# A conditioning projection with its operands swapped: the weights stream past a narrow stationary vector in four column groups, and the input is loaded first

**Trace summary.** The page is one execution under the profiler, slowest core; times in us unless marked ns, Lnnn a source line. Parts: engine busy times, 40 slices in busy tenths (PEclk is TensorE's granted clock), DMA queues, the critical chain, the costliest instruction groups (busy, mean ns, idle before and its releaser), DMA issues.

```text
span 3329.3 us, 46852 instructions
## 1 busy us (share of the span) xinstructions
PE 3156.6 (95%) x18860; PEld 3020.8 (91%) x18860; DVE 1599.6 (48%) x3031; ACT 679.9 (20%) x966; POOL 1.1 (0%) x9
## 2 busy tenths in 40 slices
PE   8999999999967999899899999899979999999995
PEld 8999999999967988898798897699879999999995
DVE  4233333333355954774494486475344433333445
ACT  2111111111123133123222312333122111111111
POOL 0000000000000000000000000000000000000000
PEclk8999999999989999999999999999989999999998
DMA  6321121121120122211212221232211111111111
GB/s 220 104 75 63 65 74 63 63 76 63 59 87 22 46 56 60 69 54 44 88 51 51 69 72 62 69 109 92 106 38 38 45 44 42 40 45 45 42 44 60
DMA packets 83139, 217.66 MB, mean 65 GB/s; under 512 B 28352, under 2 KB 28480, under 8 KB 82496
## 3 DMA queue, kind: packets, MB, share of 16 engines
q1 hardware_dynamic: 83000, 215.86, 20.1%
q10 hardware_dynamic: 8, 0.00, 0.0%
HBM read 184.03 MB, written 31.81 MB: 65 GB/s over the span
## 4 chain that ended last, share of the span: by engine, by line
PE 79%; DVE 14%; DVEq 3%; issue 2%; ACT 1%; DMA 0%; ACTq 0%; SPq 0%
PE slots L558 66%; DVE y L1106 8%; PE bank_x L620 3%; PE bank_x L741 2%; DVE w_lo L1101 1%; DVEq L1429 1%; PE bank_y L620 1%; PE bank_x L748 1%; PE bank_x L733 1%; PE bank_y L745 1%; PE bank_y L750 1%; DVE work L1143 1%; DVE work L1134 1%; DVEq L1158 1%; PE bank_y L723 1%
## 5 line engine op out<-in xcount | busy, mean ns | idle before, releaser
L558 PE MATMUL slots<-u_hi,w_hi 128*128 128x364 f32 (+1 forms) x4032 | 926.4, 338 | 61.0 <-DVE w_lo L1101 24.8
L558 PE MATMUL slots<-u_hi,w_lo 128*128 128x364 f32 (+1 forms) x4032 | 897.9, 331 | 0.0
L558 PE MATMUL slots<-u_lo,w_hi 128*128 128x364 f32 (+1 forms) x4032 | 895.3, 330 | 0.0
L558 PEld LDWEIGHTS slots<-u_hi,w_hi 128*128 128x128 f32 x4032 | 695.7, 190 | 90.2 <-issue 81.5
L558 PEld LDWEIGHTS slots<-u_hi,w_lo 128*128 128x128 f32 x4032 | 703.6, 190 | 9.0 <-issue 8.5
L558 PEld LDWEIGHTS slots<-u_lo,w_hi 128*128 128x128 f32 x4032 | 704.9, 190 | 0.0
L1101 DVE TENSOR_TENSOR w_lo<-w_raw,w_hi 128x1024 fp32r<-128x1024 f32 x220 | 268.5, 1221 | 483.4 <-ACT w_hi L838 482.4
L838 ACT ACTIVATE w_hi<-w_raw 128x1024 fp32r<-128x1024 f32 x220 | 231.5, 1052 | 810.5 <-PE slots L558 803.6
L1106 DVE SCALAR_TENSOR_TENSOR y<-glu,dw_cur,y 128x1024 f32 (+1 forms) x240 | 307.6, 1282 | 10.6 <-issue 1.4
L1106 DVE SCALAR_TENSOR_TENSOR x<-slots,m_g,x 128x728 f32<-128x728 f32 x368 | 257.8, 743 | 0.0
L1199 DVE TENSOR_TENSOR work<-work,slots 128x1092 f32<-128x1092 f32 x44 | 56.9, 1293 | 402.2 <-PE slots L558 401.8
(11 more groups left out here) (219 smaller groups left out, 2064.1 us busy)
## 6 DMA issues: line engine op xcount, KB each, us to landing
w_raw<-w_units_dram SPq DMA_DIRECT2D x220, 512.0 KB, 3.6
ada<-ada_units_dram SPq DMA_DIRECT2D x72, 512.0 KB, 4.3
st<-state_dram SPq DMA_DIRECT2D x32, 257.0 KB, 3.7
C_s_out<-st SPq DMA_DIRECT2D x32, 257.0 KB, 4.4
x_keep<-x SPq DMA_DIRECT2D x1, 4368.0 KB, 12.7
ga_keep<-th SPq DMA_DIRECT2D x8, 546.0 KB, 5.9
gb_keep<-th SPq DMA_DIRECT2D x8, 546.0 KB, 5.9
th<-gb_keep SPq DMA_DIRECT2D x8, 546.0 KB, 4.8
```

The lines of the kernel that those rows point to most:

```text
L558: last = pe.matmul(slots[:, s, g, 0:b - a], w_of(w), r[:, k, a:b], start=(k == 0 and q == 0), stop=(k == K - 1 and q == 2))
```

**Timings so far.**

| | us |
|---|---|
| median of the runs shown (3) | 3332.73 (3329.67 to 3335.37) |
| the profiled execution: its own time | 3331.09 |
| the profiled execution: span from first to last instruction | 3329.3 |
| PE busy | 3156.6 (95%) |
| DVE busy | 1599.6 (48%) |
| ACT busy | 679.9 (20%) |

**Computes.**

```python
mod = silu(c) @ w_ada + b_ada            # c: 9 x 1024, w_ada: 1024 x 9216
sh1, sc1, g1, sh2, sc2, g2, sh3, sc3, g3 = split(mod, 9)
h = rmsnorm(x, norm_ffn1) * (1 + sc1) + sh1
x = x + 0.5 * g1 * swiglu(h, w1_gate, w1_up, w1_down)
...                                       # mixer with sh2, sc2, g2; FFN2 with sh3, sc3, g3; a last norm
```

**Change tried.**

`modulate` replaces `modulate_tile`. A batch is now eight float32 matmuls. For each of the eight slices k of the 1024 inputs, the vectors (padded with zeros to 32 columns, `cs_wide`) are stationary in column group k mod 4 of the array, and the four weight tiles of the batch stream past as 512 moving columns. Each column group writes its own 32 partitions of `bank_x`, so the bank ends with four partial sums. ACT copies the bank to SBUF (`ada_copy`), and `fold_up` turns it around and adds the four parts: four float32 matmuls with the copied 128 x 128 block stationary and a 128 x 9 matrix of zeros and ones moving, into `bank_y`. DVE adds the bias from there as before. `ada_evac` for an early batch is called inside the norm, and an early batch holds two tiles of sh1 and the two matching tiles of sc1.

```diff
+            def modulate():
+                early = batch.turn is None and batch.n < EARLY_ADA
+                i = batch.n % 2 if early else 0
+                if batch.turn is not None or batch.n:
+                    pe.wait_ge(ada_copied, batch())
+                pe.wait_ge(ada_in[i], ...)
                 for k in range(KT):
-                    last = pe.matmul(b[:, 16 * j:16 * j + NV], ada[:, j, k * P:(k + 1) * P], cs[:, k, :],
-                                     start=(k == 0), stop=(k == KT - 1))
+                    q = 32 * (k % 4)
+                    last = pe.matmul(bank_x[q:q + 32, :], cs_wide[:, k, :], ada_bufs[i][:, :, k * P:(k + 1) * P],
+                                     start=(k < 4), stop=(k >= 4))
                 last.then_inc(ada_used, 1)
+            def fold_up():
+                if folds.turn is not None or folds.n:
+                    pe.wait_ge(ada_free, folds())
+                pe.wait_ge(ada_copied, folds(1))
                 for j in range(AB):
+                    last = pe.matmul(bank_y[:, 16 * j:16 * j + NV], ada_sum[:, j * P:(j + 1) * P], fold[:], start=True, stop=True)
+                last.then_inc(ada_folded, 1)
 # PE, before FFN1
+            reduce_features(ss, sq_added, KT)
+            for n in range(EARLY_ADA):
+                modulate()
+                fold_up()
 # PE, inside FFN1: (unit number, after k)
+                at = {(1, 5): (modulate,), (2, 1): (fold_up,), (2, 2): (modulate,), (2, 6): (fold_up,), (2, 7): (modulate,),
+                      (3, 3): (fold_up,), (3, 4): (modulate,), (3, 7): (fold_up,)} if ada_too else {}
 # PE, in each of the ten turns
-                            modulate_tile("x", j)
+                        if ada_too and j == 0:
+                            modulate()
+                        if ada_too and j == 2:
+                            fold_up()
 # ACT
+            def ada_copy():
+                act.wait_ge(ada_used, batch(1))
+                act.activation(ada_sum[:], bank_x[:], ACT.Copy).then_inc(ada_copied, 1)
+            def early_copies(k):
+                for _ in range({0: 2, 1: 1, 3: 1, 7: 1}.get(k, 0)):
+                    ada_copy()
...
+            norm(0, before_tile=early_copies)
 # DVE, before scaled(k) of the first norm
+            def early_mods(k):
+                if k % 2 == 0:
+                    ada_evac()
...
```

More of the change, by code:

```diff
@@ L240, in trunk @@
         w_in = [sem(f"w_in{i}") for i in range(2)]
-        ada_in = [sem(f"ada_in{i}") for i in range(AB)]
+        ada_in = [sem(f"ada_in{i}") for i in range(2)]
         w_split, unit_done, part_done = sem("w_split"), sem("unit_done"), sem("part_done")
@@ L334, in load_unit @@
                 unit.add()
[L336 to L343, removed]
-            def load_ada():
-                for j in range(AB):
-                    load_ada_tile(j)
+            def load_ada():
+                if batch.turn is None and batch.n < EARLY_ADA:
+                    n, i = batch.n, batch.n % 2
+                    if n >= 2:
+                        sp.wait_ge(ada_used, n - 1)
+                    for j in range(AB):
+                        tile = 2 * n + j if j < 2 else KT + 2 * n + j - 2
+                        sp.dma_start(ada_bufs[i][:, j, :], t_in["ada_units"][tile]).then_inc(ada_in[i], 16)
+                else:
+                    sp.wait_ge(ada_used, batch())
+                    for j in range(AB):
+                        n = batch() * AB + j
+                        src = t_in["ada_units"][n] if batch.turn is None else t_in["ada_units"][bass.ds(n, 1)].rearrange("o p n -> p (o n)")
+                        sp.dma_start(ada[:, j, :], src).then_inc(ada_in[0], 16)
+                batch.add()
             sp.dma_start(cs[:], t_in["c"]).then_inc(c_in, 16)
-            load_ada()
             for dst, name in ((b_ada, "b_ada"), (b_in, "b_in"), (vecs, "vecs"), (w_dw, "w_dw")):
@@ L363, in _ @@
             load_unit()
+            load_ada()
+            load_ada()
+            load_ada()
             load_unit()
-            for _ in range(4):
+            load_unit()
+            load_ada()
+            load_unit()
+            load_ada()
+            load_unit()
+            load_ada()
+            with repeat(sp, FG - 1, (unit, 6), (batch, 1)):
                 load_ada()
-                if unit.n < 4:
-                    load_unit()
-            with repeat(sp, FG - 1, (unit, 6), (batch, 1)):
                 for n in range(6):
                     load_unit()
[L372 to L375, removed]
             load_unit()
@@ L540, in _ @@
         def _(pe):
-            jobs, batch = Jobs(), Tally()
+            jobs, batch, folds = Jobs(), Tally(), Tally()
             hid = Tally()
@@ L639, in ffn, with between, step @@
             def ffn(p, ada_too):
[L640 to L645, removed]
+                at = {(1, 5): (modulate,), (2, 1): (fold_up,), (2, 2): (modulate,), (2, 6): (fold_up,), (2, 7): (modulate,),
+                      (3, 3): (fold_up,), (3, 4): (modulate,), (3, 7): (fold_up,)} if ada_too else {}
+                def between(n):
+                    def step(k):
+                        for do in at.get((n, k), ()):
+                            do()
+                    return step
+                project_pair(u_hi, u_lo, h_ready, p * KT, between(1))
+                project(u_hi, u_lo, between=between(2))
+                project(u_hi, u_lo, between=between(3))
                 hid.add(2)
-                extra = [(batch, 1)] if ada_too else []
+                extra = [(batch, 1), (folds, 1)] if ada_too else []
                 with repeat(pe, FG - 1, *jobs.per(12, 6, 6), (hid, 2), *extra):
@@ L656, in ffn @@
                 down()
+            pe.wait_ge(consts_ready, 1)
+            reduce_features(ss, sq_added, KT)
             pe.wait_ge(cs_ready, 1)
[L660 to L664, removed]
+            pe.wait_ge(fold_ready, 1)
+            for n in range(EARLY_ADA):
+                modulate()
+                fold_up()
             ffn(0, True)
@@ L692, in _ @@
             pe.wait_ge(rows_act, 4)
-            pe.wait_ge(ada_free, batch.n)
+            pe.wait_ge(ada_free, folds.n)
             pe.wait_ge(tables, 5)
@@ L889, in ffn @@
                     high(j, jobs.take_unit())
+                    if ada_too and j == 0:
+                        ada_copy()
+                        ada_copy()
                     split_high()
-                with repeat(act, FG - 1, *jobs.per(12, 6, 6), (ahead, 6)):
+                if ada_too:
+                    ada_copy()
+                extra = [(batch, 1)] if ada_too else []
+                with repeat(act, FG - 1, *jobs.per(12, 6, 6), (ahead, 6), *extra):
                     gate()
                     split_high()
+                    if ada_too:
+                        ada_copy()
                     up = jobs.take_unit()
@@ L1082, in _ @@
                 jobs.take_unit()
-            norm(2, before=lambda k: split_high() if k < KT - 1 else None, after_squares=split_high)
+            norm(2, before_square=lambda k: split_high() if k < KT - 1 else None, after_squares=split_high)
             ffn(False)
```

108 lines of the change are left out of this document (59 added, 49 removed).

**Estimate beforehand.** PE was taken to bound the kernel, with waits deciding the part before FFN1's loop. Savings of 9.5 us at the start and 20.5 in ten turns gave 30, hence 3302 us, range 3264 to 3345.

**After the run.** Run time went down by 1.6%.

The changed kernel takes 3280.14 us (median of 4 runs, 3278.11 to 3281.22), the kernel before in the same runs 3334.05 (3329.67 to 3337.14). The ratio is 0.984, interval 0.9828 to 0.9853: 54 us, 1.6% faster. What happened in the loop is the rival that I gave 0.22.

The account below looks back on a forecast made before the run.

Parts of the forecast that it names:

- the rival that I gave 0.22: Batches: column groups have queues of their own, four passes run at once, 1.65 us a batch, about 3273 us; chance 0.22.
- four abreast: Batches: passes in four column groups run at once, 1.65 us a batch, about 3273 us; chance 0.22.
- the sum behind 3302: Whole kernel, two passes abreast: 9.5 us saved at the start plus 20.5 in the loop; chance 0.47.
- A batch, 3.7 us: FFN1's loop: a batch's 16 wide passes run two at a time, nine slots of 0.41 us.
- PE starts matmuls in program order: Batches: a matmul's second pass waits for its first in the same group, so two passes run at a time.
- the shape change of 0.2: FFN1's loop: changing matmul shape twice a batch adds 0.2 us, bounds 0 and 0.85.
- The start, 9.5 us: Before FFN1's loop: the loop starts at 139.8 instead of 149.35, 9.5 us earlier, bounds 2 and 20.
- The two new waits, 3.1 and 4.3 us: Before FFN1's loop: PE waits 3.1 us before unit 3 and 4.3 before the last fold, behind ACT's batch copies.
- The clock rival (0.10): FFN1's loop: PE's clock falls at each batch, costing 1.7 us a turn, about 3319 us; chance 0.10.
- One after the other (0.21): Batches: column groups don't overlap, 6.6 us for a batch's passes, about 3350 us; chance 0.21.
- Everything after FFN1 is unchanged: Stretch behind FFN1, mixer included: the change neither saves nor costs time there.
- behind the data transfers: Mixer loop's head, theory for the 64-instruction shift: two code fetches follow one another behind transfers, making a second 2.6 to 2.9 us gap.

Follow-up runs that it names:

- the run with neighbours in one group: Changed kernel with a batch's matmuls in the order 0, 4, 1, 5, 2, 6, 3, 7, so two neighbours use the same column group: 3275.2 us.
- the reordered kernel: Changed kernel with another order of splits, copies and evacuations on ScalarE and VectorE in FFN1's first group, TensorE's program untouched: 3267.68 us, ratio 0.9811.
- the run with one group: Changed kernel with all eight matmuls of a batch in one column group of 32, the rest of the bank zero: 3355.86 us.

**Why the prediction came out as it did.**

The measured time lies in the range because the range took in four abreast at its low end; the sum behind 3302 failed in the step named first.

- **A batch, 3.7 us: mis-sized, 1.7 too many.** The step that failed is "PE starts matmuls in program order", so that two passes run abreast. Four do, in both orders tried. A pass step of 0.41 us was right (0.43), the shape change of 0.2 too (about 0.15 with all else), the fold's 0.85 too (0.79 in the chain, at 86.88). With four abreast the sum is 1.65 + 0.85 + 0.2 = 2.7 a turn; measured 1.86 + 0.79 = 2.65. The rival's 41 us for ten turns are 41.6 (10 x 4.16).
- The Trainium skill, page TensorE: Matmul & The Clock Gate, Part 3, says that matmuls start strictly in program order; the run with neighbours in one group doesn't agree (1.88 us where that order needs 13 steps, 5.5), as long as the stream has the order of the source. The measurement decides. The same part's 2.38x for three column tiles, from which I estimated 2.1 us a batch, fits better: 6.98/1.86 = 3.75x here for four. That the total of 3280 by that estimate was met is luck: a shorter batch and an earlier start than it assumed, and the 9.1 us given back, cancel.
- **The Trainium skill, page TensorEngine Tiling (Array Packing), Key Properties, on draining at a change of mode:** no run here prices it alone. Whatever it costs is inside the 0.14 to 0.16 us above and some 0.1 us ahead of a batch, whose first pass starts 0.61 us after the last group of three FFN1 matmuls (662.35 to 662.96), where the next such group starts after 0.50.
- **The start, 9.5 us: measured 22.8.** Of the 13.3 us more, batches 4 to 7 give 4 x 1.84 = 7.4 (the same term). FFN1's start gives 2.3, and that it was so near is partly luck: the prediction let it wait for the load of batch 3, while the trace shows PE at batch 3 by 43.75, and its fold released by DVE's evacuation of batch 2 (50.29 in the chain), that is by the norm's pace. Up to the reciprocal the start came as forecast (its end 34.24 against 34.5), and with two batches loaded ahead of x it moved by 9.9 us. Of the other 3.6, roughly 1.7 stood in the wrong place (the slow start behind the last fold comes after the loop's start, see below), and two allowances were not used up: 1.1 of the 2.0 for the clock in the first pair (108 matmuls in 19.32 us where 3.07 for 18 gives 18.4), and 0.8 of the 1 us for a load (batch 6 waited 0.20).
- **The two new waits, 3.1 and 4.3 us: right in size, the second in part by luck.** Measured 3.00 and 4.12. The first has the cause named. Of the second the prediction named the copy of batch 7 on ACT, which ends at 125.43; DVE's evacuation of batch 6, which stands behind `hid_lo` and which the prediction didn't count, ends at 125.44. Moving the copy alone was not tried; the reordered kernel moves both, and shows that nothing else stood behind the two waits.
- **The clock rival (0.10): refuted** by clock 1.00 from 150 to 400 us. **One after the other (0.21): refuted**, and its price (3350) near that of the run with one group (3355.86).
- **FFN1 as a whole.** 22.8 + 41.6 = 64.4, less 1.6 for the loop's first unit at the lower clock, less 1.7 because the last tile of the last turn had covered part of PE's wait for the last `hid_lo` (2.25 us with it, 3.93 without): 61.1, measured 60.2; the other 0.9 is open.
- **"Everything after FFN1 is unchanged": failed.** The instructions are; their place in PE's code is not. That gave back most of the 9.1 us: 7.9 fall in the mixer's stretch (1164.92 against 1157.00), and moving code alone was worth 9.5 and 10.0 there, one in each direction. The other 1.2 were lost ahead of the mixer's first state store, and I didn't look into them. Had all four passes been foreseen, 3273 would still have been 7 us off for this reason.

**What to carry to other kernels.**

Float32 matmuls with 32 output rows in different column groups ran four at a time in both orders tried, so this narrow product with large weights was cheapest with the weights streaming past four groups (2.65 us a turn with the fold, against 6.8), and one narrow window of the trace gives its price. The order on an engine has a price of its own: two copies on ACT and two evacuations on DVE, moved out of the way of what TensorE waited for, saved 10 us. And where a gap at a loop's head bears no releaser, move the code by idle instructions, by more than one distance (here 2 moved the second gap, 8 left one gap of 7.2 us, 20 and 64 one of 4.8 to 5.2), before explaining it by the work.

**What the runs showed of the hardware that I had not expected.**

TensorE's gap at the head of the loop over heads takes 4.8 to 5.4 us where the code lies well (four kernels, two turns each), and two gaps sum to 7.7 to 9.9 where a second one stands among the first matmuls (eight kernels). In the changed kernel's first gap the data transfers move 327 GB/s, in a stretch around its second 35 (stretch, us, busy of PE, PEld, DVE, ACT, POOL; clock, DMA share, GB/s; the kernel after):

```profile
1299.40:1306.40 7.00, 0.01 (x1) 0.01 (x1) 1.10 (x4) 0.00 (x0) 0.00 (x0) 0.50 0.88 327
1306.80:1309.90 3.10, 0.56 (x2) 0.39 (x2) 3.02 (x6) 0.00 (x0) 0.00 (x0) 0.50 0.10 35
```

So a second gap stands even with the transfers nearly idle: five of the sixteen, those behind a first gap of 6.75 us or more, take 2.1 to 2.6 us while the transfers move 26 to 35 GB/s, and "behind the data transfers" in my theory doesn't hold for them. The other eleven take 2.8 to 3.7 us at 83 to 154 GB/s; whether the transfers make that difference was not tried. What the rest of the first gap is, transfers or the jump itself, was not tried either. FFN1's loop shows no such gap, and from 250 to 860 us of the changed kernel the DMA view counts no packet of the kind instruction at all, against 13 between the gaps of one turn of the loop over heads (1311 to 1586 us). So the code of FFN1's loop seems not to be brought in again; why is open.
